# Earlier norms, five one-time landing places and unread TensorE products in a two-block transformer step

### What is the reference?

```python
def first_block(x, ...):
    for l in range(DEPTH):
        x = x + _mixer(x, ...)                 # starts with _rmsnorm(x, norm_g)
        x = x + _expert_choice_ffn(x, ...)

def _expert_choice_ffn(x, norm_g, w_router, w_e_gate, w_e_up, w_e_down):
    xn = _rmsnorm(x, norm_g)
    aff = jax.nn.softmax((xn @ w_router).astype(jnp.float32), axis=-1)
    cap = CAPACITY_FACTOR * S // N_EXPERTS     # 2 * 256 // 16 = 32
    gate, idx = lax.top_k(jnp.swapaxes(aff, 1, 2), cap)
    xg = xn[bidx, idx]
    h = (jax.nn.silu(jnp.einsum('becd,edf->becf', xg, w_e_gate))
         * jnp.einsum('becd,edf->becf', xg, w_e_up))
    yo = jnp.einsum('becf,efd->becd', h, w_e_down) * gate[..., None].astype(xg.dtype)
    return jnp.zeros((B, S, D), yo.dtype).at[bidx, idx].add(yo)

def second_block(x, c, ...):
    for l in range(DEPTH):
        h = rms_norm(x, norm1_w[l]) * (1.0 + sc1[:, None]) + sh1[:, None]
        x = x + g1[:, None] * token_mixer(h, ...)
        h = rms_norm(x, norm2_w[l]) * (1.0 + sc2[:, None]) + sh2[:, None]
        x = x + g2[:, None] * moe(h, ...)
    return rms_norm(x, final_norm_w)
```

### Which lines change?

The input x, a small first part of the constants, and the vectors are waited for by separate counts, and the rest of the constants is loaded after nine pieces. ScalarE squares x as soon as x is there. The norm's two token tiles are handed to TensorE one at a time. In the first routing, the high and low parts of the tokens are made after the softmax and after the first one-hot matrices, and the first four experts' tokens are gathered in eight banks, all high parts first. Five places in place of three are used once, for pieces 67, 68, 71, 73 and 75 in place of 57 to 59; the first group of experts leaves the loop. TensorE multiplies constants (or x) into a bank that nobody reads, at four points.

```diff
-EXTRA = 3
+ASIDE = [N_MIX1 + i for i in (10, 11, 14, 16, 18)]
+EXTRA = len(ASIDE)
+def in_ring(n):
+    return n - N_MIX1 - sum(1 for i in ASIDE if i < n)
 def slot_of(n):
     if n < N_MIX1:
         return n % MIX1_SLOTS
-    if n < N_MIX1 + EXTRA:
-        return SLOTS + n - N_MIX1
-    return LATER[(n - N_MIX1 - EXTRA) % SLOTS]
+    if n in ASIDE:
+        return SLOTS + ASIDE.index(n)
+    return LATER[in_ring(n) % SLOTS]
 def landings(n):
     if n < N_MIX1:
         return n // MIX1_SLOTS + 1
-    if n < N_MIX1 + EXTRA:
+    if n in ASIDE:
         return EXTRA
-    return sum(1 for i in range(N_MIX1) if i % MIX1_SLOTS == slot_of(n)) + (n - N_MIX1 - EXTRA) // SLOTS + 1
+    return sum(1 for i in range(N_MIX1) if i % MIX1_SLOTS == slot_of(n)) + in_ring(n) // SLOTS + 1
...
+        xg_first = cols(work, w0 + 1024, KD, P)
+        xg_rest = cols(work, w0 + 2048, KD, 3 * P)
+        backT = cols(work, w0 + 5120, 4, S)
+        tokens_aside = [work[:, w0 + 2048 + PC * i:w0 + 2048 + PC * (i + 1)] for i in range(2)]
+        weighted = cols(work, w0 + 6144, TT, E1 * CAP)
+        w0 += 7168
...
+        ring = ring + tuple(Region(v) for v in tokens_aside)
...
+            def keep_busy(n, v):
+                b = rotation[fill_count[0] % len(rotation)]
+                if to_empty[b]:
+                    pe.wait_ge(bank_emptied[b], to_empty[b])
+                for _ in range(n):
+                    pe.matmul(bank[b][:, 0:v.shape[1]], v[:, 0:P], v, start=True, stop=True)
...
-                pe.wait_ge(sem("x_normed"), n)
                 for t in range(TT):
+                    pe.wait_ge(sem("x_normed"), TT * NORMED[name] + t + 1)
...
-            pe.wait_ge(inputs_landed, 48)
+            pe.wait_ge(x_landed, 16)
+            keep_busy(5, x_t[:, 0, 0:S])
+            pe.wait_ge(inputs_landed, 32)
             turn_x("xT", 1)
...
             complete(last, "router")
+            keep_busy(2, cst[:, 0:512])
             pe.wait_ge(sem("affinity_ready"), 1)
             turn("affT", [(aff[:, t, :], P) for t in range(TT)])
+            keep_busy(5, cst[:, 0:512])
...
+            pe.wait_ge(sem("xn_high_ready"), TT)
+            ps = [fill(f"xg_first{k}") for k in range(KD)]
+            for k in range(KD):
+                gather1(ps[k][:, 0:P], k, 0, P, [xn_high])
             pe.wait_ge(sem("xn_low_ready"), TT)
-            for h in range(2):
-                ps = fill(f"xg_first{h}")
-                for i in range(4):
-                    last = gather1(ps[:, i * P:(i + 1) * P], 4 * h + i, 0, P)
-                complete(last, f"xg_first{h}")
+            for k in range(KD):
+                complete(gather1(ps[k][:, 0:P], k, 0, P, [xn_low]), f"xg_first{k}")
...
-            def piece_in_loop(n, it, rounds):
-                pe.wait_ge(landed[slot_of(n)], it * (16 * rounds) + 16 * landings(n))
+            def piece_in_loop(n, it):
+                if isinstance(it, int):
+                    n += 72 * it
+                    pe.wait_ge(landed[slot_of(n)], 16 * landings(n))
+                else:
+                    n += 72
+                    pe.wait_ge(landed[slot_of(n)], it * (16 * 6) + 16 * (landings(n) - 6))
                 return ring[slot_of(n)].ap()
...
-            if e1_groups > 1:
-                with pe.Fori(0, e1_groups - 1) as it:
-                    group1(it, False)
+            group1(0, False)
+            with pe.Fori(1, e1_groups - 1) as it:
+                group1(it, False)
             group1(e1_groups - 1, True)
...
+            keep_busy(3, cst[:, 0:512])
             turn_x("xW", 4)
...
+            act.wait_ge(x_landed, 16)
+            for t in range(TT):
+                steps.mark(act.activation(xn_t[:, t, :], x_t[:, t, :], ACT.Square, accum_out=sq_sum[:, t:t + 1]))
+            steps.settle()
+            act.wait_ge(inputs_landed, 32)
+            inverse_root(rstd, sq_sum, D).then_inc(sem("rstd_ready"), 1)
...
+                act.wait_ge(*full(f"xU{t}{t}"))
+                act.activation(xnT[:, 4 * t:4 * t + 4, t * P:(t + 1) * P], cols(held(f"xU{t}{t}"), 0, 4, P),
+                               ACT.Copy).then_inc(emptied(f"xU{t}{t}"), 1)
+                act.wait_ge(*was_emptied(f"xU{t}{t}"))
+                act.nop().then_inc(sem("xnT_ready"), 1)
...
-            tokens_high(0)
...
-            tokens_high(1)
+            for t in range(TT):
+                tokens_high(t)
...
-                    steps.mark(ts(xn_t[:, t, :], x_t[:, t, :], rstd[:, t:t + 1], None, ALU.mult))
-                steps.settle()
-                dve.nop().then_inc(sem("x_normed"), 1)
...
-            for t, half in ((0, 0), (0, 1), (1, 0)):
+            for t, half in ((0, 1), (1, 0)):
...
-            tokens_low(0)
             dve.wait_ge(sem("affinity_exp"), 1)
             steps.link(dve.reciprocal(sm1, sm1))
             tt(aff, aff, spread(sm1, E1), ALU.mult).then_inc(sem("affinity_ready"), 1)
-            tokens_low(1)
...
             onehot_of1(0, 4)
-            for h in range(2):
-                dve.wait_ge(*full(f"xg_first{h}"))
-                steps.link(tt(xg[:, 4 * h:4 * h + 4, 0:P], cols(held(f"xg_first{h}"), 0, 4, P),
-                              spread(V("ffn_g", 4 * h, 4 * h + 4), P), ALU.mult))
-                dve.nop().then_inc(emptied(f"xg_first{h}"), 1)
+            for t in range(TT):
+                tokens_low(t)
+            for k in range(KD):
+                dve.wait_ge(*full(f"xg_first{k}"))
+                steps.link(ts(xg_first[:, k, :], held(f"xg_first{k}")[:, 0:P], V("ffn_g", k, k + 1), None, ALU.mult))
+                dve.nop().then_inc(emptied(f"xg_first{k}"), 1)
...
-            sp.dma_start(x_t, x_in.rearrange("o (t p) d -> p (o t) d", p=P)).then_inc(inputs_landed, 16)
-            sp.dma_start(cst, cst_in).then_inc(inputs_landed, 16)
+            sp.dma_start(x_t, x_in.rearrange("o (t p) d -> p (o t) d", p=P)).then_inc(x_landed, 16)
+            sp.dma_start(cst[:, 0:CN_FIRST], cst_in[:, 0:CN_FIRST]).then_inc(inputs_landed, 16)
             sp.dma_start(vec, vec_in).then_inc(inputs_landed, 16)
             n_pieces = len(order)
             assert order.index("e0gu0") == N_MIX1
             for n in range(N_MIX1):
+                if n == MIX1_SLOTS:
+                    sp.dma_start(cst[:, CN_FIRST:], cst_in[:, CN_FIRST:]).then_inc(constants_landed, 16)
                 if n >= MIX1_SLOTS:
                     sp.wait_ge(piece_used, n + 1 - MIX1_SLOTS)
                 sp.dma_start(ring[slot_of(n)].ap(), stream_in[n]).then_inc(landed[slot_of(n)], 16)
-            for m in range(SLOTS):
+            landing = [n for n in range(N_MIX1, n_pieces) if n not in ASIDE]
+            for m, n in enumerate(landing[:SLOTS]):
                 if m < 5:
                     sp.wait_ge(piece_used, N_MIX1 - 9 + m + 1)
                 elif m < 8:
                     sp.wait_ge(sem("merged_ready"), 4)
                 else:
                     sp.wait_ge(piece_used, N_MIX1 - 4 + (m - 8) + 1)
-                n = N_MIX1 + EXTRA + m
                 sp.dma_start(ring[slot_of(n)].ap(), stream_in[n]).then_inc(landed[slot_of(n)], 16)
-            for n in range(N_MIX1, N_MIX1 + EXTRA):
-                if n == N_MIX1 + 1:
+            for i, n in enumerate(ASIDE):
+                if i == EXTRA - 2:
                     sp.wait_ge(sem("rstd_ready"), 2)
-                if n == N_MIX1 + 2:
+                if i == EXTRA - 1:
                     sp.wait_ge(*full("logit_parts"))
                 sp.dma_start(ring[slot_of(n)].ap(), stream_in[n]).then_inc(landed[slot_of(n)], 16)
-            full_rounds = (n_pieces - N_MIX1 - EXTRA) // SLOTS
-            with sp.Fori(1, full_rounds) as i:
+            for m, n in enumerate(landing[SLOTS:3 * SLOTS]):
+                sp.wait_ge(piece_used, landing[m] + 1)
+                sp.dma_start(ring[slot_of(n)].ap(), stream_in[n]).then_inc(landed[slot_of(n)], 16)
+            full_rounds = len(landing) // SLOTS
+            with sp.Fori(3, full_rounds) as i:
```

More of the change, by code:

```diff
@@ L84 @@
 WP_ORDER = (2, 3, 0, 1)
+NORMED = dict(xT=0, xV=1, xW=2)
 GATES_BY_ACT = dict(decay_rate=1, lb=2, keep=3, query=4, log_keep=5, decay_log=6)
+BRANCHES = dict(conv_done=1, heads_roped=2, memory_normed=3, conv_out=4)
 ROUTED = dict(mask=1, gates=2, keys=3, slots=4)
@@ L121 @@
            lb0=4, lb1=4, n2w=8, router2=512, rbias=64)
-CST = dict(ident=128, ones=128, tri=128, mmask=768, levels=LEVELS * 128, iota=32, gbefore=64,
-           cos=32, sin=32, eps=1, row=1)
+CST = dict(ident=128, ones=128, eps=1, row=1, tri=128, mmask=768, levels=LEVELS * 128, iota=32, gbefore=64,
+           cos=32, sin=32)
 def offsets(widths):
@@ L136 @@
 COFF, CN_ALL = offsets(CST)
+CN_FIRST = COFF["tri"][0]
 def build(nc, x_in, stream_in, experts_in, vec_in, cst_in, finw_in, out, order, e1_groups=E1 // 4):
@@ L252, in build @@
         piece_used = sem("piece_used")
-        inputs_landed = sem("inputs_landed")
```

(71 more changed lines are left out.)

### What did one profiled run look like?

One profiled execution on the slowest core, in us unless ns is written; L12 is line 12 of the kernel. 1 busy time (PEld: TensorE's weight loads), 2 busy tenths in 40 slices (PEclk: granted clock), 3 DMA queues, 4 the chain that ended last, 5 costly groups with the idle time before them and its releaser, 6 DMA issues.

```text
span 1883.0 us, 25350 instructions
## 1 busy us (share of the span) xinstructions
PE 1741.5 (92%) x9362; PEld 896.7 (48%) x9362; DVE 554.1 (29%) x1142; ACT 357.8 (19%) x670; POOL 30.7 (2%) x36
## 2 busy tenths in 40 slices
PE   6999999799989999888999999899699999999996
PEld 5997788432222222222222298788344444444442
DVE  4874365400000000000000136756722222222222
ACT  4333322210000000000000142254221222222222
POOL 0000000000000000000000000021000000000000
PEclk9999999799999999999999989889899999999999
DMA  9774225499999999999999963200399999999995
GB/s 375 288 299 171 90 90 200 181 423 421 422 421 422 421 422 421 422 422 422 421 421 421 421 228 134 90 1 1 121 421 417 408 418 413 409 412 412 417 399 211
DMA packets 83894, 608.71 MB, mean 323 GB/s; under 512 B 9296, under 2 KB 9296, under 8 KB 10064
## 3 DMA queue, kind: packets, MB, share of 16 engines
q1 hardware_dynamic: 83648, 606.81, 79.1%
q10 hardware_dynamic: 144, 0.52, 0.1%
HBM read 700.62 MB, written 1.05 MB: 373 GB/s over the span
## 4 chain that ended last, share of the span: by engine, by line
PE 70%; DMA 17%; DVE 8%; ACT 2%; issue 2%; SPq 0%; DVEq 0%; ACTq 0%
PE bank L892 18%; DMA piece<-stream 16%; PE bank L1275 11%; PE bank L527 7%; PE bank L1286 6%; PE bank L1252 4%; PE bank L515 3%; PE bank L1301 3%; PE bank L869 3%; PE bank L770 2%; PE bank L537 2%; DMA piece<-experts 1%; PE bank L565 1%; PE bank L491 1%; PE bank L1089 1%
## 5 line engine op out<-in xcount | busy, mean ns | idle before, releaser
L869 PE MATMUL bank<-piece,work 128*32 128x512 f32 x1512 | 302.6, 601 | 44.1 <-DMA piece<-stream 40.9
L892 PE MATMUL bank<-piece,work 128*32 128x512 f32 x768 | 332.3, 592 | 9.6 <-DMA piece<-stream 8.9
L1275 PE MATMUL bank<-piece,work 128*32 128x512 f32 (+1 forms) x1536 | 226.6, 594 | 0.9 <-issue 0.9
L892 PEld LDWEIGHTS bank<-piece,work 128*32 128x32 f32 x768 | 83.2, 110 | 257.6 <-issue 249.0
L869 PEld LDWEIGHTS bank<-piece,work 128*32 128x32 f32 x1512 | 69.4, 109 | 249.8 <-issue 134.1
L1275 PEld LDWEIGHTS bank<-piece,work 128*32 128x32 f32 (+1 forms) x1536 | 67.4, 119 | 142.4 <-issue 141.1
L1286 PE MATMUL bank<-piece,work 128*32 128x512 f32 (+1 forms) x768 | 123.5, 600 | 7.8 <-DMA piece<-experts 4.3
L1643 ACT ACTIVATE work<-bank 96x512 f32<-96x512 f32 x16 | 9.5, 592 | 595.7 <-PE bank L869 595.7
L2341 DVE COPY work<-bank 128x384 f32<-128x384 f32 x16 | 8.9, 557 | 370.4 <-PE bank L880 370.4
L1252 PEld LDWEIGHTS bank<-work_r 128*128 128x128 f32 x512 | 64.1, 188 | 50.3 <-issue 49.1
L2805 DVE SCALAR_TENSOR_TENSOR work<-work,bank 128x256 f32<-128x256 f32 x32 | 15.4, 480 | 235.7 <-ACT work L1928 235.7
(11 more groups left out here) (436 smaller groups left out, 1893.2 us busy)
## 6 DMA issues: line engine op xcount, KB each, us to landing
piece<-stream SPq DMA_DIRECT2D x374, 1024.0 KB
piece<-experts SPq DMA_DIRECT2D x288, 1024.0 KB
cst<-const_pack SPq DMA_DIRECT2D x1, 1105.0 KB, 7.1
x_t<-x SPq DMA_DIRECT2D x1, 1024.0 KB, 4.9
work<-stream SPq DMA_DIRECT2D x1, 1024.0 KB, 6.8
xn_t<-stream SPq DMA_DIRECT2D x1, 1024.0 KB, 4.7
xnT<-stream SPq DMA_DIRECT2D x1, 1024.0 KB, 7.4
result<-xn_t SPq DMA_DIRECT2D x2, 512.0 KB, 2.6
```

Source lines behind the costliest of these rows:

```text
L869: last = pe.matmul(bank[2 * m + i % 2][CAP * t:CAP * (t + 1), :], tokens[:, k, :], w[:, c, :], start=(k == 0), stop=(k == KD - 1))
L892: last = pe.matmul(bank[4 + half][CAP * j:CAP * (j + 1), :], hid1T[j % 2][:, f % 4, f // 4, :], w[:, ff, half * 512:(half + 1) * 512], sta ...
L1275: last = pe.matmul(H_BANK[width * i:width * (i + 1), :], xg2[g // 2 % 2][:, k, c:c + width], w[i][:, kk, :], start=(k == 0), stop=(k == KD ...
```

### What were the times without the change?

| | |
|---|---|
| median of 3 runs | 1884.23 us (1882.61 to 1888.23) |
| profiled execution's own time | 1884.83 us |
| span of the profile | 1883.0 us |
| PE busy | 1741.5 us (92%) |
| DVE / ACT busy | 554.1 / 357.8 us |
| x, from issue to landing | 4.9 us |
| constants (1105 KB), from issue to landing | 7.1 us |
| DMA share and GB/s, 340 to 360 us | 0.54, 211 |
| granted clock, 340 to 360 us and 360 to 380 us | 0.63, 0.77 |
| DMA share, 600 to 900 us | 1.01 |

### What was expected?

Limits: input landing at the start, TensorE's pace in the mixer behind it, loading in the first block's experts. Gains of 6 (start) + 15.5 (places, selection, gathering) + 1.5 (last norm) = 23 us give 1861 us, range 1854 to 1870.

### Did it help?

Faster: a run takes 1.1% less time than it did.

| | before | after |
|---|---|---|
| median | 1883.42 us (4 runs, 1880.11 to 1888.23) | 1862.37 us (4 runs, 1862.02 to 1862.76) |
| profiled execution's own time | 1884.83 us | 1862.22 us |
| span of the profile | 1883.0 us | 1860.4 us |
| mean granted clock | 0.979 | 0.986 |

The ratio is 0.9886, with a 95% interval from 0.9864 to 0.9908: faster beyond the noise, though by little over 1%: 21.05 us between the medians and 22.6 us between the two profiles. The time lies 1.4 us from the predicted one. The interval's width comes from the runs of before, which spread over 8 us; the four of after lie within 0.74 us.

A forecast was written before the change was run, and what follows sets the result against it.

The forecast's parts named there:

- Start: First norm: squares wait for x alone, 5.3 us less; first tile handed over alone, 0.7 more; 6 us carried through the mixer.
- Order of the places: Ahead of the first block's experts: the first piece used, not the fourth, frees a place for loading; about 6 us gained.
- the restart: Weight loading resumes some 1 us, 1.8 at the lower clock, after the first expert's first product.
- Two more places: Two more pieces loaded in the pause before the first block's experts, 2 x 2.49 = 5 us.
- Selection and gathering: First routing: reordered work starts the expert 2 us earlier; a higher clock shrinks the 7.09 us gathering by about 2.5.
- the rise of the clock: At first selection and gathering, clock of 0.50 rises if unread products work; gathering shrinks by about 2.5 us.
- Last norm: At the last norm and selection, a gain of 1.5 us.
- The stall that the prediction named as its main danger: New place order stalls loading behind the other experts' gathering once, 20 us; with other losses about 1890 us; slower: 0.02.

### Why was the prediction right, and what it had wrong?

The kernel became 21.05 us faster (1883.42 to 1862.37; 23 were forecast). The main cause is the loading of the first block's expert weights, which bounds the stretch of the 16 experts (422 GB/s, 2.49 us for each 1 MB piece): it resumes earlier and with two more pieces already there. With the landing places that are used only once put back as before (three, for the first three pieces), the kernel took 1869.99 us, and the stretch of the experts 712.68 us in place of 703.82. The second cause is the earlier first norm: with the start alone as before, it took 1868.96 us.

- Start, forecast 6 us (5.3 for squares that wait for x alone, 0.7 for the first tile handed over alone): about right. The squares begin at 5.85 us, as x lands, in place of 11.13 behind the vectors and a table load; the mixer's split products begin 5.67 us earlier and its last projection 6.13 us. That last figure is one pair of profiles: five further kernels with this start, or nearly, reach the last projection 2.6 to 6.6 us ahead of the kernel before, and what in the first mixer differs between them isn't known. With the start alone as before the median was 6.6 us higher, though its four runs spread over 5.8 us. The 0.7 us for the tile counted only while the start was late. With the new start the split products wait for a weight piece that lands at about 17.4 us, and they began at 21.78 us with the tiles handed over together and at 21.83 us with single tiles and no unread products. With both, as in the changed kernel, they began at 22.29 us, because the unread products on x kept TensorE busy until 10.51 us, past the moment at which both tiles were ready.
- Order of the places, forecast about 6 us: mechanism right, size 4.1 us. The queue resumed 3.64 us after the first expert's first product in place of 7.77. The step that failed is the restart "1 us, 1.8 at the lower clock" after the first product, which comes near an even share of the expert's 16.16 us among its 12 pieces (1.35 us). But products go in threes, each three in two passes of 0.85 us at half clock; the fourth product of a piece falls into the second three, so even the first piece is not used up before 4 x 0.85 = 3.4 us. The piece that freed a place before, the fourth, profited from the clock coming back on the way.
- Two more places, forecast 2 x 2.49 = 5 us: right. With three places in place of five, but for late pieces, the stretch of the experts was 4.95 us longer and the kernel took 1866.67 us.
- Selection and gathering, forecast 2 us from the order of work and 2.5 from the clock: 2.25 us in all. The first part came: the gathering starts 37.32 us after the first mixer's last projection in place of 39.45. The order of work was not put back by itself, so these 2.13 us are read from the two chains alone. The step that failed is the rise of the clock: from the start of the gathering to the first expert it is 8.02 us in place of 8.14. The unread products ended at 345.72 us, and TensorE was busy 0.30 us of the two from 346 to 348; between 349 and 350 us the clock fell to 0.50, under the second half of the gathering and the first expert's first pieces. Besides, VectorE now reads the gathered tokens in eight pieces 0.6 us apart, and from 351.49 us on these reads and not TensorE's products lead to the first expert, so a higher clock could have shortened only the 3.3 us before. Without any unread products the kernel took 1863.21 us, 0.8 us more, a difference inside the noise: they are no main cause.
- Last norm, forecast 1.5 us: 1.56. It takes both parts: without the unread products this stretch is 80.83 us, with the tiles handed over together 80.76, before 80.11, with both 78.55. Why each part alone is slower than neither was not tried; in both of these kernels one group of eight products took 6.4 to 6.5 us, and 5.2 in the other two.
- Not forecast, the second mixer's norm, 2.56 us: there are no unread products there. The first tile comes 0.7 us earlier, TensorE idles 1.20 in place of 1.91 us, and the clock stays up under the transposes and the modulation (1.84 in place of 3.41 us). With the tiles handed over together the stretch went back to 11.85 us and the kernel to 1867.08.
- Not forecast, the second mixer, 2.86 us: in part the clock there too (sixteen products of one group took 1.89 us in place of 2.90, at 0.88 in place of 0.50). What GpSimd's faster products (1382 ns in place of 1560) give isn't shown: with its constants back in their old columns the stretch was 0.48 us longer, less than the spread. The kernels that share the change spread over 198.2 to 201.2 us in this stretch, so the size isn't settled. Most of that spread is in its first sixteen products, those with the second mixer's norm, which took 3.67 us in three of these kernels and 5.35 to 5.94 in the others; without them it is 194.6 to 195.7 us, against 197.2 before.
- Against the gain: with the places as before, the changed kernel's stretch of the experts is still 1.05 us longer than before the change (712.68 against 711.63). The windows show 421 GB/s in more places in place of 422, but these are rounded figures; the cause was not tried and is open. The second experts take 0.57 us more, which says nothing: this stretch lay between 509.4 and 514.4 us in the kernels that share the change.

The stall that the prediction named as its main danger, behind the gathering for the other experts, didn't come: from 362 to 400 us the DMA share stays at 1.01 or 1.02, and in the windows of the experts behind that at 1.01.

So the total was right partly by luck: the overestimates, 1.9 us on the restart and 2.25 on selection and gathering, were covered by 5.4 us that nobody had counted.

The Trainium skill, TensorE: Matmul & The Clock Gate, Part 1, says that the gate follows how busy TensorE has been lately, that it knows two rates, and that the number of slow matmuls varies between runs of one kernel. The traces agree with the first two: stretches stand at 0.50 or at 1.00, and fall to 0.50 behind idle time. No kernel here has two profiles, so the third isn't shown; but the same sixteen products with the second mixer's norm took 5.35 or 3.67 us in kernels whose chain up to them was the same 9.30 us.

### What carries over to other kernels?

In a stretch bound by loading, look at the pause ahead of it. Every place more that can be filled in the pause is worth one piece's transfer, and the piece whose use restarts the queue should be the very first one (worth 3.9 us here), so one-time buffers belong to pieces used later, not to the first. Keep idle times of TensorE ahead of a dense stretch short by handing over tile by tile, if what sets the time there is the norm and not a load that lands later; unread products that ended 2.5 us before the useful ones didn't keep the clock up under them here. Whether they would pay if they lasted until the useful ones begin, no run shows.

### What did the runs show of the hardware?

- A shift of 8 bytes in where one operand starts changed GpSimd's 128x512 f32 products from 1560 to 1382 ns in the mean (1.26 to 1.09 us undisturbed), and putting it back restored 1560 ns. The Trainium skill, SBUF — State Buffer, section Operand start alignment, says that its alignment rule is about legality and that the runs behind it timed nothing; this gives one duration.
- The same tile-wise hand-over was worth nothing at the first norm, where a weight piece landed later than the norm was done, and 2.54 us at the second mixer's norm. There, with an idle time of 1.20 us ahead of the transposes (six kernels) the clock stayed at 1.00 under them, and with 1.91 us (two kernels) it fell to 0.50; most of the cost came behind the wait, under 3 to 5 us of products that had nothing to do with it.
- The granted clock can be held through a stretch of pure VectorE work by products that nobody reads (1.00 from 338 to 349 us, against 0.50 from 340 us on without them) and still be lost after they end, under the products that are needed: they ended at 345.72 us, the gathering began at 348.19, and the clock fell between 349 and 350 us.
